# Gates, norms and convolutions spread among the first projection's weight rests, with conditioning units between its units

## The diff under test

The stream puts conditioning units between the projection's units; TensorE reads eight of them between the projections instead of none to three; the norms' sums move into the projection of unit 4 and their rows into that of unit 3, and the gate rows follow the last projection. ScalarE and VectorE get the gates, the convolutions' steps and the norms in a fixed order between single parts. `norm` gets a buffer of its own instead of lying over the low half of the turned input, and the program's scratch for dynamic transfers is set to 4096.

```diff
+    order = c(0, *FIRST_COND) + e(0) + c(0, 4) + e(1) + c(0, 5) + e(2) + c(0, 6) + e(5) + c(0, 7)
+    order += e(4) + c(0, 8, 9) + e(3) + c(0, 10, 11) + c(1, *range(N_COND))
-    order = c(0, *FIRST_COND) + e(0, 1, 2, 5, 4, 3) + c(0, *range(4, N_COND)) + c(1, *range(N_COND))
...
-        norm = arena[:, LO_AT:LO_AT + 2048]
+        norm = sb("norm", [P, 2048])[:]
...
 # TensorE
                     if j < 3:
                         last.then_inc(S["piece_used"], 1)
+                cond_rows()
...
             project(("ev_in", 5), 0, 256)
-            project(("ev_in", 4), 0)
             cond_rows()
-            project(("ev_in", 3), 0)
+            project(("ev_in", 4), 0, second=norms, second_at=(2, 0))
             cond_rows(2)
-            pe.wait_ge(S["squared"], 1)
...
-            cond_rows()
+            project(("ev_in", 3), 0, second=norm_rows, second_at=(2, 0))
+            cond_rows(2)
             pe.wait_ge(S["g_rhs"], 1)
...
 # ScalarE
+            for u in range(2):
+                split_ahead("ev_in", u)
+                rows(u)
+            split_to(part_no["ev_in", 5, 0] + 1)
+            gate_rows(0, "q_act")
+            split_to(part_no["ev_in", 5, 1] + 1)
+            square_rows(0, "q_act")
+            split_to(part_no["ev_in", 5, 2] + 1)
+            rows(2)
...
+            split_to(part_no["ev_in", 3, 0] + 1)
             bank, free = filled(act, "l2")
             f(l2_col, bank[:, 0:2 * NTH], ACT.Sqrt, bias=eps_n).then_inc(free, 1)
+            split_to(part_no["ev_in", 3, 2] + 1)
...
 # VectorE
+            for i, parts in enumerate((((1, 3), (2, 0), (2, 1), (2, 2)), ((2, 3), (5, 0), (5, 1), (5, 2)),
+                                       ((5, 3), (4, 0), (4, 1), (4, 2)))):
+                for j, (u, n) in enumerate(parts):
+                    split_part(u, n)
+                    conv(i, j)
+            split_part(4, 3)
+            split_part(3, 0)
             taken(dve, "l2")
             V.then(nc.vector.reciprocal(l2_col, l2_col))
             for i in range(2):
                 tt(norm[:, 1024 * i:1024 * i + 1024].rearrange("p (b j) -> p b j", b=NTH),
                    per_row(l2_col[:, NTH * i:NTH * i + NTH], P), over_all(ident, NTH), ALU.mult).then_inc(S["l2_diag"], 1)
+                split_part(3, 1 + i)
+            split_part(3, 3)
...
-    nc = bacc.Bacc("TRN2", target_bir_lowering=False, num_devices=1)
+    nc = bacc.Bacc("TRN2", target_bir_lowering=False, num_devices=1, dynamic_dma_scratch_size=4096)
```

More of the change, by code:

```diff
@@ L124 @@
 N_COND = 12
-COND_BATCHES = (tuple((0, u) for u in FIRST_COND), tuple((0, u) for u in range(4, N_COND)) + tuple((1, u) for u in range(3)),
-                tuple((1, u) for u in range(3, N_COND)))
+COND_BATCHES = (tuple((0, u) for u in FIRST_COND), tuple((0, u) for u in range(4, N_COND)) + tuple((1, u) for u in range(5)),
+                tuple((1, u) for u in range(5, N_COND)))
 BATCH_OF = {key: b for b, batch in enumerate(COND_BATCHES) for key in batch}
@@ L157, in pe_order @@
     o += [("ev_in", u, i) for u in range(3) for i in range(4)]
-    o += [("ev_in", u, t) for u in (5, 4, 3) for t in range(NT)]
-    o += [("l2",)] + [("g_row", t) for t in range(NT)] + [("l2_row", i) for i in range(4)]
-    o += [("b_row", t) for t in range(NT)] + [("g_after",)]
+    o += [("ev_in", u, t) for u in (5, 4) for t in range(NT)] + [("l2",)]
+    o += [("ev_in", 3, t) for t in range(NT)] + [("l2_row", i) for i in range(4)]
+    o += [("g_row", t) for t in range(NT)] + [("b_row", t) for t in range(NT)] + [("g_after",)]
     o += [("k_tok", t) for t in range(NT)] + [("v_tok", t) for t in range(NT)]
@@ L774, in part, with project @@
                 return [part_buffer(key, i) for i in range(2)]
-            def project(key, stage, n=512, steps=None, second=None):
+            def project(key, stage, n=512, steps=None, second=None, second_at=(0, 1)):
                 outs = [to_fill(pe, *key, t) for t in range(NT)]
                 for j, t in steps or [(j, t) for j in range(4) for t in range(NT)]:
-                    if second and (j, t) == (0, 1):
+                    if second and (j, t) == second_at:
                         second()
@@ L837, in _, with norms, norm_rows @@
                         last.then_inc(S["piece_used"], 1)
+                cond_rows()
+            def norms():
+                pe.wait_ge(S["squared"], 1)
+                bank, full = to_fill(pe, "l2")
+                for b in range(2 * NTH):
+                    last = mm(bank[:, b:b + 1], norm[:, b * P:(b + 1) * P], ones[:, 0:1], start=True, stop=True)
+                last.then_inc(full, 1)
+            def norm_rows():
+                for i in range(4):
+                    pe.wait_ge(S["l2_diag"], i // 2 + 1)
+                    bank, full = to_fill(pe, "l2_row", i)
+                    mm(bank[:], ones, norm[:, 512 * i:512 * i + 512], start=True, stop=True).then_inc(full, 1)
             project(("ev_in", 5), 0, 256)
-            project(("ev_in", 4), 0)
             cond_rows()
-            project(("ev_in", 3), 0)
+            project(("ev_in", 4), 0, second=norms, second_at=(2, 0))
             cond_rows(2)
-            pe.wait_ge(S["squared"], 1)
[L845 to L848, removed]
-            cond_rows()
+            project(("ev_in", 3), 0, second=norm_rows, second_at=(2, 0))
+            cond_rows(2)
             pe.wait_ge(S["g_rhs"], 1)
@@ L854, in _ @@
                 mm(bank[:], ones, g_rhs[:, GH * t:GH * t + GH], start=True, stop=True).then_inc(full, 1)
[L855 to L862, removed]
             pe.wait_ge(S["b_rhs"], 1)
@@ L1334, in _ @@
             copy(("ab",), ab, lambda b: b[:, 0:NT * NE].rearrange("p (t n) -> p t n", t=NT))
[L1335 to L1349, removed]
             act.wait_ge(S["gates_in"], 32)
@@ L1355, in _, with rows, gate_rows, square_rows @@
             f(alog, alog, ACT.Exp).then_inc(S["gate_exp"], 1)
+            def rows(u):
+                for i in range(4):
+                    copy(("ev_in", u, i), conv_x[:, 4 * u + i, CONV_W - 1:], lambda b: b[:, 0:SEQ])
+            def gate_rows(i, name):
+                act.wait_ge(S["conv_done"], i + 1)
+                f(conv_y[:, GH * i:GH * i + GH], conv_y[:, GH * i:GH * i + GH], ACT.Silu).then_inc(S[name], 1)
+            def square_rows(i, name):
+                act.wait_ge(S[name], 1)
+                return f(norm[:, 1024 * i:1024 * i + 1024].rearrange("p (c t) -> p c t", c=GH),
+                         conv_y[:, GH * i:GH * i + GH], ACT.Square)
@@ new lines, in _ @@
+            act.wait_ge(S["pads_zero"], 1)
+            for u in range(2):
[7 more added lines that the diff above has]
+            rows(2)
+            split_to(part_no["ev_in", 4, 0] + 1)
+            gate_rows(1, "k_act")
+            split_to(part_no["ev_in", 4, 1] + 1)
@@ new lines, in _ @@
+            square_rows(1, "k_act").then_inc(S["squared"], 1)
+            split_to(part_no["ev_in", 4, 2] + 1)
+            for t in range(NT):
+                bank, free = filled(act, "ev_in", 5, t)
+                f(att_qk[:, t, SH:], bank[:, 0:P].rearrange("p (h d) -> p h d", h=SKV), ACT.Copy).then_inc(S["k_raw"], 1)
+                f(att_v[:, t], bank[:, P:2 * P], ACT.Copy).then_inc(free, 1)
+            split_to(part_no["ev_in", 3, 0] + 1)
+            bank, free = filled(act, "l2")
+            f(l2_col, bank[:, 0:2 * NTH], ACT.Sqrt, bias=eps_n).then_inc(free, 1)
@@ L1357, in _ @@
+            split_to(part_no["ev_in", 3, 2] + 1)
+            for t in range(NT):
+                copy(("ev_in", 4, t), att_qk[:, t, 0:SH].rearrange("p (g v) d -> p g v d", v=SKV),
+                     lambda b: b[:].rearrange("p (v g d) -> p g v d", v=SKV, g=SG))
+            split_ahead("ev_in", 3)
+            gate_rows(2, "v_act")
             act.wait_ge(S["h_ready"], 4)
-            split_ahead("ev_in", 3)
             for t in range(NT):
                 copy(("ev_in", 3, t), zs[:, t], func=ACT.Silu)
-            for name, lo in (("q_act", 0), ("k_act", GH), ("v_act", 2 * GH)):
-                act.wait_ge(S["conv_done"], lo // GH + 1)
-                f(conv_y[:, lo:lo + GH], conv_y[:, lo:lo + GH], ACT.Silu).then_inc(S[name], 1)
@@ L1364, in _ @@
[L1364 to L1370, removed]
             for t in range(NT):
@@ L1762, in _ @@
             split_to(BUFS)
-            split_ahead("ev_in", 0)
             taken(dve, "ab")
@@ L1770, in _, with split_part @@
             ts(as8(g_b), ab[:, :, GH:2 * GH], -1.0, 80.0, ALU.mult, ALU.min).then_inc(S["gate_in"], 1)
[L1772 to L1790, removed]
+            def split_part(u, j):
+                split_to(part_no["ev_in", u, j] + 1)
+            split_part(0, 3)
             dve.wait_ge(S["gate_exp"], 3)
@@ L1799, in _ @@
             V.then(ts(g_d, g_b, 1.0 / 17, None, ALU.mult))
+            split_part(1, 0)
             for n in range(15, 1, -2):
@@ L1803, in _ @@
             V.then(ts(g_c, g_c, 0.0, None, ALU.max))
+            split_part(1, 1)
```

(20 more changed lines are left out.)

## The computation

```python
mod = silu(c) @ cond_w[layer] + cond_b[layer]        # 12 column units of 512 a layer
sh_m, sc_m, g_m, sh_f, sc_f, g_f = split(mod, 6)
h = x * (1 + sc_m) + sh_m
a_qkv, a_z, a_a, a_b, b_q, b_k, b_v = split_cols(h @ w_in, EVEN_WIDTHS)
a_qkv = silu(causal_conv(a_qkv, conv_w))             # 4 taps, 12 blocks of 128 channels
a_q, a_k = l2_normalize(a_q), l2_normalize(a_k)
g = -exp(a_log) * softplus(a_a + dt_bias)            # gates
beta = sigmoid(a_b)
o_a = gated_delta_rule(a_q, a_k, a_v, g, beta)       # chunks of 64, triangular inverse
o_b = sink_window_attention(rotary(b_q), rotary(b_k), b_v, sinks)
```

## The kernel as it stood

| what | value |
|---|---|
| median of 3 executions | 1715.4 us (1714.05 to 1716.75) |
| the profiled execution: time, span | 1719.67 us, 1717.8 us |
| mean granted TensorE clock | 0.976 |
| busy share PE, DVE, ACT, POOL | 94%, 75%, 59%, 6% |
| DMA share at 60 to 80, 80 to 100, 100 to 120 us | 0.32, 0.46, 0.45 |
| DMA share at 120 to 140, 140 to 160, 160 to 180 us | 0.80, 1.05, 0.86 |
| granted clock in the same six stretches | 1.00, 1.00, 0.83, 1.00, 0.91, 0.83 |
| conditioning units loaded between 30 and 260 us | 20 of 2048 KB, 10.2 us from issue to landing |

### Its profile

The page is one execution under the profiler, slowest core; times in us unless marked ns, Lnnn a source line. Parts: engine busy times, 40 slices in busy tenths (PEclk is TensorE's granted clock), DMA queues, the critical chain, the costliest instruction groups (busy, mean ns, idle before and its releaser), DMA issues.

```text
span 1717.8 us, 20079 instructions
## 1 busy us (share of the span) xinstructions
PE 1614.4 (94%) x7810; PEld 1291.7 (75%) x7810; DVE 1290.3 (75%) x1176; ACT 1008.5 (59%) x867; POOL 103.6 (6%) x78
## 2 busy tenths in 40 slices
PE   4887999999989999789999999999999999999996
PEld 1772776788868777568888888888888888888875
DVE  1573737665467665778888899899898888898987
ACT  0432225444444444357777777777777777777775
POOL 0000402020001000220000000000000000000004
PEclk8999999999999999889999999999999999999998
DMA  9349686875445444469999999999999999999994
GB/s 328 137 153 384 247 305 210 280 234 195 155 153 193 154 147 171 147 239 388 388 385 388 370 387 384 373 388 381 366 390 378 386 389 369 388 380 365 389 376 159
DMA packets 234370, 515.33 MB, mean 300 GB/s; under 512 B 8936, under 2 KB 40960, under 8 KB 234176
## 3 DMA queue, kind: packets, MB, share of 16 engines
q1 hardware_dynamic: 228272, 491.99, 78.6%
q10 hardware_dynamic: 2992, 11.79, 1.9%
q0 software_dynamic: 3008, 10.20, 1.9%
HBM read 507.15 MB, written 13.11 MB: 303 GB/s over the span
## 4 chain that ended last, share of the span: by engine, by line
PE 86%; DVE 7%; DMA 3%; issue 2%; ACT 2%; POOL 0%; POOLq 0%; DVEq 0%; SPq 0%
PE bank L751 25%; PE bank L753 25%; PE bank L752 25%; DMA ring<-in_cond_w 3%; PE bank L730 2%; PE bank L918 2%; PE bank L1182 1%; PE bank L746 1%; DVE arena L1783 1%; DVE w_part L1642 1%; ACT w_part L1309 1%; PE bank L1164 0%; DVE w_lo L1653 0%; PE bank L1173 0%; PE bank L763 0%
## 5 line engine op out<-in xcount | busy, mean ns | idle before, releaser
L1653 DVE TENSOR_TENSOR w_lo<-ring,w_hi 128x2048 fp32r<-128x2048 f32 x336 | 764.6, 2289 | 104.4 <-ACT w_hi L1538 102.6
L1538 ACT ACTIVATE w_hi<-ring 128x2048 fp32r<-128x2048 f32 x334 | 640.5, 1918 | 195.2 <-PE bank L753 190.4
L751 PE MATMUL bank<-w_lo,heT_hi 128*128 128x512 f32 x896 | 353.7, 395 | 3.8 <-DVE w_lo L1653 2.3
L753 PE MATMUL bank<-w_hi,heT_hi 128*128 128x512 f32 x896 | 349.7, 390 | 0.0
L752 PE MATMUL bank<-w_hi,heT_lo 128*128 128x512 f32 x896 | 349.0, 389 | 0.0
L1642 DVE TENSOR_TENSOR w_part<-ring,w_part 128x1024 fp32r<-128x1024 f32 (+1 forms) x162 | 200.6, 1249 | 179.4 <-ACT w_part L1309 175.3
L1309 ACT ACTIVATE w_part<-ring 128x1024 fp32r<-128x1024 f32 (+1 forms) x162 | 168.9, 1049 | 234.3 <-PE bank L753 228.8
L751 PEld LDWEIGHTS bank<-w_lo,heT_hi 128*128 128x128 f32 x896 | 168.3, 188 | 39.0 <-issue 5.9
L753 PEld LDWEIGHTS bank<-w_hi,heT_hi 128*128 128x128 f32 x896 | 168.2, 188 | 35.8
L751 PE MATMUL bank<-w_part,hT_hi 128*128 128x512 f32 (+1 forms) x448 | 178.9, 399 | 16.6 <-DVE w_part L1642 11.6
L752 PEld LDWEIGHTS bank<-w_hi,heT_lo 128*128 128x128 f32 x896 | 168.4, 188 | 33.7
(11 more groups left out here) (341 smaller groups left out, 1541.4 us busy)
## 6 DMA issues: line engine op xcount, KB each, us to landing
ring<-in_moe_w_up SPq DMA_DIRECT2D x224, 1024.0 KB, 8.6
ring<-in_moe_w_down SPq DMA_DIRECT2D x112, 1024.0 KB, 7.6
ring<-in_cond_w SPq DMA_DIRECT2D x24, 2048.0 KB, 10.9
ring<-in_ffn_w_up SPq DMA_DIRECT2D x22, 1024.0 KB, 9.0
ring<-in_od_w_in SPq DMA_DIRECT2D x8, 2048.0 KB, 7.8
ring<-in_ev_w_in SPq DMA_DIRECT2D x5, 2048.0 KB, 12.4
ring<-in_ffn_w_down SPq DMA_DIRECT2D x5, 2048.0 KB, 7.6
ring<-in_od_w_in SPq DMA_DIRECT2D x8, 1024.0 KB, 7.7
```

The source lines that it names most:

```text
L751: mm(bank, lhs[0], rhs[1], start=start, stop=False)
L753: return mm(bank, lhs[0], rhs[0], start=False, stop=stop)
L1538: f(w_hi[:, n % 3], half_landed(act, it, u, half), ACT.Copy) \
L1653: tt(w_lo[:, buf], at, w_hi[:, buf].bitcast(F32), ALU.subtract).then_inc(S["w_lo"], 1)
```

## On the chip

Run time went down by 0.82%.

The changed kernel took 1701.02 us (median of 4 executions, 1700.54 to 1701.35) against 1714.72 us before (4 executions, 1713.8 to 1716.75): a ratio of 0.9918, 95% interval 0.9901 to 0.9935, or 13.7 us less: under 1%, but clear of noise. The profiled execution took 1700.71 us. The one before was a long one, 1719.67 us; so the two traces differ by 19 us, about 5 us more than the medians. Of these, 2.1 us lie ahead of the stretch in question, which starts between 54.9 and 58.8 us in the eight traces, whichever the kernel, and some 1.3 us far behind it; the rest was not placed.

A forecast was written before the change was run, and what follows sets the result against it. TensorE was taken to bound the kernel and the changed stretch; 8.2 + 5.4 + 3.5 + 1.8 - 3 gave about 16 us saved, so 1699 us, range 1688 to 1710 us.

The forecast's parts named there:

- the new waits: Unit 4's slot freed shortly before use, and the last projection waiting for the norms' diagonals: 3 us put on both, an estimate.
- Eight loads come during the projections, so the 8.2 us of waits for conditioning weights go: TensorE's waits for late conditioning weights, 8.2 us, go nearly whole, as eight conditioning loads come while TensorE projects.
- The loads could cost as much as they save: Three-slot ring: six projection units each waiting 6 us cost 36 us against 19 saved, giving 1732 us; slower had chance 0.08.
- Most of the 5.4 us of rests goes, as a convolution step stands between two rests: TensorE's 5.4 us of waits for weight rests behind VectorE's convolutions mostly go, without four convolution steps in a row.
- The decay steps' waits of 4.3 and 1.5 us stay: TensorE's waits for the decay chain, 4.3 and 1.5 us, stay, since gate rows still follow the last projection.
- Two slow conditioning units become fast, 3.5 us: Two conditioning units that TensorE works through slowly after waits become fast, saving about 3.5 us.
- One unit fewer behind, 1.8 us, and nothing gives it back: One conditioning unit fewer behind the inverse's first level saves 1.8 us; TensorE bounds there too, so no gain is lost.

## Afterwards

### Why the prediction came out near, and where its reasons were wrong

The forecast was 1699 us from a sum of about 16 us; measured were 1701.0 us and 13.7 us less. The direction and the size were right. The reason that carried half of the sum was not, and that the size came out all the same is in part luck: a wait of 4.3 us that was to stay went, while the new waits took more than was put on them.

**The main cause is the order of the steps, above all that of the norms.** With the steps as changed but all conditioning loads behind the projection and their reads late, the whole gain was there: 1698.2 us against 1715.1. With the steps as before nothing that was done to the loads and reads helped. With the norms' sums and rows put back behind the last projection, and all else as changed, the kernel took 1710.1 us: 9.1 of the 13.7 us were gone. Part of the 9.1 us, not separated, is that the norms' products also fill the time in which unit 3's load arrives. Convolutions and gates were not run apart from each other; what the kernel with the norms behind still gains, 5 us, is theirs and the rest's (the loads' places, the buffer of its own for the norms, the scratch setting and the banks' order, which were not separated). In the kernel before, 53 us lay between the last projection and the inverse's first transposes, with norm sums, square root, diagonals and norm rows one after the other on three engines; in the changed kernel 22 us, as the norms are done while TensorE still projects.

**"Eight loads come during the projections, so the 8.2 us of waits for conditioning weights go": the failed step.** The waits went, but they were worth nothing by themselves. With the loads and reads put between the units alone, no wait for a conditioning unit was left and the kernel took 1718.0 us against 1715.1, no difference clear of noise. Moving the reads late alone, which takes the same waits away, gave 1718.6 us. A wait for weights was what ended last on TensorE; behind it stood the chain of norm and decay steps, which takes 40 us from the last projection's end to the inverse's first transposes with no load in it, in both of these runs. With the loads put between the units the last projection also ends 12.8 us later, as five more reads and longer waits now lie ahead of its end, so the first product of the inverse came at 189.0 us as before (189.3). With the reads late the chain left some gain, 4.1 us up to the output projection, and that projection gave 3.1 us of it back, because its own load then waited for a slot.

**"The loads could cost as much as they save" (the way to slower: each of six units waiting 6 us).** One unit waited, for 4.2 us. The sum had 3 us for all new waits; they took 5.6, the other 1.4 us at the inverse's first transposes. With unit 4's load ahead of conditioning unit 7's, and that unit's read behind unit 4, the kernel took 1694.5 us, 6.6 us less; some 1.6 us of that is the slow clock behind the wait, and some 1.5 us a wait ahead of the output projection that a read put behind now fills.

**"Most of the 5.4 us of rests goes, as a convolution step stands between two rests."** Right: the only wait for a rest that is left is that late load. But with the old steps and the new loads, waits for rests grew to 9.5 us, so this term was never independent of the first.

**"The decay steps' waits of 4.3 and 1.5 us stay."** The steps took 16.8 us (151.13 to 167.93) after 18.9 us, so the chain stayed, and the 1.5 us became 2.9. The 4.3 us did not stay: that wait is in no run with the new order of banks, and stood at 4.8 us in both other runs with the old one. By the list of banks, the second beta row then took the bank that the first gate row still held; that it was the bank was read from the list, not tried by itself.

**"Two slow conditioning units become fast, 3.5 us."** They did, from 3.64 and 3.36 us to 1.85 us each, but TensorE's busy time fell by 1.8 us only: the stretch holds one read more, and some products of unit 4 became slow instead, which cost some 3 us. **"One unit fewer behind, 1.8 us, and nothing gives it back"**: behind the stretch 1.4 us were gained; the read that is gone had filled a wait ahead of the output projection, where TensorE now waits 1.8 instead of 0.3 us.

### What to carry to other kernels

A wait at the end of a chain is worth its length only if nothing as long stands beside it: before counting it as gain, remove it in thought and follow what the engine would wait for next. Steps that depend on early units alone belong among the later units' parts, where the busy engine covers their latency. And when a ring of three slots gets other units between its own, list for each unit which read frees its slot and how long before its use: one swap of two neighbours, with a read put behind, was worth 6.6 us here.

### What the runs showed of the hardware

TensorE's clock can fall without an idle time in the trace. Windows of the changed kernel: behind the wait for unit 4, the norms' sums, the rest of unit 4 behind them, and what followed:

```profile
109.67:117.00 7.33, 7.33 (x27) 5.88 (x27) 7.33 (x15) 4.00 (x8) 0.00 (x0) 0.77 0.84 310
117.00:120.51 3.51, 3.51 (x34) 3.51 (x32) 0.57 (x1) 0.00 (x0) 0.00 (x0) 0.97 0.49 137
120.51:127.63 7.12, 7.12 (x29) 5.50 (x32) 0.00 (x0) 0.69 (x1) 0.00 (x0) 0.78 0.61 230
127.63:137.00 9.37, 9.37 (x57) 5.67 (x58) 7.34 (x7) 7.58 (x10) 0.00 (x0) 1.00 0.69 242
```

After the 4.2 us wait the clock was at the lower of its two levels (1.2 and 2.4 GHz) for about 4 us. After the norms' sums, 32 products of one column in 3.51 us in which TensorE counts as busy throughout, it was there again for about 3 us: the two windows have 0.77 and 0.78. A product of 512 columns then starts every 0.43 us instead of every 0.23 us, as in the chain of waits:

```profile
121.58 0.43 PE bank L754
...
125.14 0.23 PE bank L753
```

The Trainium skill gives 426.7 and 215.7 ns for it (TensorE: Matmul & The Clock Gate, in the section "Wait — 56ns, not 53.3ns?"); the trace agrees with the first, and is some 5% above the second (227 ns by its starts).

The same fall came without any wait ahead of the sums: in the kernel with unit 4 loaded earlier, sums from 110.96 to 114.59 us were followed by 0.76 up to 121.84 us. It did not come in the kernel before, where the sums ran at the full clock between conditioning reads and the clock stayed there; its windows of the sums and of what followed:

```profile
137.57:141.26 3.69, 3.69 (x36) 3.67 (x40) 0.00 (x0) 1.20 (x1) 0.00 (x0) 1.00 1.05 387
141.26:145.03 3.77, 3.77 (x20) 1.02 (x20) 2.61 (x3) 2.15 (x3) 0.00 (x0) 1.00 1.05 387
```

What makes the difference is not shown. In the changed kernel the fall behind the small products that were put in as a filler cost about 7 products at 0.2 us each, and they were worth it.
